# The D x skip term of a hybrid SSD/gMLP layer: diagonal matmuls, or scalar-tensor-tensor adds by VectorE in PSUM

## The chip, the cores and the metric

The kernel runs on the 8 cores of one Trainium2 chip, with no traffic between them. Each core takes half of one prompt stream (4,096 positions) and four of the 32 sample streams (128 positions). The metric is device microseconds of the slowest core, the median of a few executions.

## The reference, cut to what matters

```python
h = rms_norm(x, g_pre) * (1 + scale[:, None]) + shift[:, None]
z, xbc, dt_raw, u, v, gt = split(h @ w_in)
xbc, conv_new = causal_conv(xbc, conv_prev, conv_w, conv_b)     # width 4, then SiLU
xs, bm, cm = split(xbc)
y, ssm_new = ssd_scan(xs, dt, a, bm, cm, ssm_prev)
y = y + d_skip[:, None] * xs                                    # the skip term: one factor per head
ssd_out = y * silu(z)                                           # the gating product
gmlp_out = silu(gt) * u * gmlp_spatial(v_n, w_s, b_s)
mix = concatenate([ssd_out, gmlp_out]) @ w_out
out = x + gate[:, None] * rms_norm(mix, g_post)
```

Per chunk of 128 positions the skip term is 1,024 channels by 128 positions, each channel scaled by the D of its head.

## The kernel before

The work is a hand-written list of steps (`make_plan`), and every engine walks the same list and issues its own part of each step, in that order. Semaphores connect the engines. Part 1 (to about 890 us) runs over 16 super-tiles of 256 positions twice, for the state of the first half (F) and for the gMLP branch of the core's own half (M). Part 2, where the change lies, runs over the core's own 16 super-tiles and the sample tile, in halves: one half handles one chunk of 128 positions. There are 33 chunks, 32 of the prompt and the last of the sample tile. Channels lie on the partitions, positions in columns.

One half of part 2 has these steps, in the order of the list. Step names are those of the code, `c` a position of the loop, lines are those of the profile.

- `xb`/`xa`/`tp`/`sl`, three times: the input projection of two blocks of 128 channels into psX (PE, L889), its last conv tap on ACT into acc (L1191), three further taps by VectorE (DVE) for each of the two blocks, so six instructions (L1425, scalar_tensor_tensor, 128x256, reading psX), then SiLU on ACT (L1213). The next `xb` may start on psX when five of the six taps are done (its second block when all are).
- `o`, four quarters: the output projection into psO (PE, L1084). Quarters 0 and 1 use the gMLP branch (gC), quarters 2 and 3 the gated SSD branch (bufB) of the chunk before; quarter 2 waits for that chunk's `ye`.
- `tx` (PE, transposes, L958), `lx` (DVE: LX L1601, XDD L1603, each 128x1024). XDD frees the psG bank of `tx`, and `cb` takes that bank again.
- `mz` (PE, L1033, into psQ; waits for the `ye` steps of the chunk before), `tb` (L968), `cb` (L1040), `mc` (DVE, mCBT, L1620), `zs` (DVE, ZS, L1610).
- `sg` twice (PE, L1049), `ew` (ACT, L1322), `em` (GpSimd, POOL, EW, L791): the decay matrix of each head group. `ms` and `hu` (PE L999, DVE L1452): the state.
- `oe`: square sum on ACT (L1330), rsqrt on POOL (`small`, L809), tmpo on DVE (L1643), residual sum and store on POOL (L812, L814).
- `z` twice (PE, L855), each followed by one `ym` and one `ye`: `ym` builds four blocks of y in one bank of psQ, `ye` gates them with silu(z) into bufB (DVE, L1631, 128x512).

For each of its four blocks `ym` issues two matmuls with a diagonal matrix (D split into a high and a low bf16 part, L1059), one that transposes ZS into place (L1061), and then eight for the chunk's own positions (L1068). The order at the end of a half and at the start of the next is, on DVE: tmpo, six taps (L1425), `ye` 0, `ye` 1, six taps, LX, XDD, mCBT, six taps, ZS. Two lists are written out as:

```python
add(zv, "z", i, 2 * j)
add(s_, "ym", a, j, 0)
add(s_, "ye", a, j, 0)
add(zv, "z", i, 2 * j + 1)
add(s_, "ym", a, j, 1)
add(s_, "ye", a, j, 1)
conv(p + 2, "sl")
```

At the start of part 2 (step `p2`) DVE builds the two diagonal matrices with four small instructions (L1581 to L1586). A PSUM bank of psG alternates between users (`turn` in `build`); psQ is one pair of banks shared by `mz`, `ms` and `ym`.

Of the kernel before, what the change touches and what calls it, by code (L numbers as in the profile page):

```python
# [7 lines left out]
BF16 = mybir.dt.bfloat16  # L8
AF = mybir.ActivationFunctionType
ALU = mybir.AluOpType  # L10
# [248 lines left out]
def build(nf, nm):  # L259
    assert nf == nm  # L260
    n = nf
# [81 lines left out]
    def q_full_at(step, half=1):  # L343
        return 2 * q_use[step] - 1 + half
# [4 lines left out]
    with ExitStack() as st:  # L349
        def sb(name, shape, dt, where=None):  # L350
            return (where or st).enter_context(nc.sbuf_tensor(name, list(shape), dt))
# [4 lines left out]
        def sem(name):  # L356
            return st.enter_context(nc.semaphore(name))
# [61 lines left out]
        LX = sb("LX", [128, D], BF16)  # L419
        ZS = sb("ZS", [128, D], BF16)  # L420
        tmpo = sb("tmpo", [128, D], F32)
        diagD = [sb("diagD0", [128, 8, 128], BF16), sb("diagD1", [128, 8, 128], BF16)]
        Dsplit = [sb("Dhi", [128, 8], BF16), sb("Dlo", [128, 8], BF16)]
        res = [sb("res0", [128, D], F32), sb("res1", [128, D], F32)]
        Hbf = sb("Hbf", [128, D], BF16)
        GG = [sb("GG0", [128, D], F32), sb("GG1", [128, D], F32)]
# [59 lines left out]
        st_step, vr_done, nmr_done, vg_full, vn_step = (  # L486
            sem(x) for x in ("st_step", "vr_done", "nmr_done", "vg_full", "vn_step"))

        m2_full, ewm_full, diag_ready = (sem(x) for x in ("m2_full", "ewm_full", "diag_ready"))

        ssq2, var2, rstd2, res_sum = (sem(x) for x in ("ssq2", "var2", "rstd2", "res_sum"))

# [327 lines left out]
        def pe_prog(e):  # L820
# [38 lines left out]
            for step in plan:  # L859
# [175 lines left out]
                elif kind == "cb":  # L1035
                    _, s, j = step
                    g = n + s
                    slot = g_take(step)
                    for gr in range(2):
                        r = e.matmul(psG[slot][:, gr * 128:(gr + 1) * 128], lhsT=BC[g % 2][:, gr, j * 128:(j + 1) * 128],  # L1040
                                     rhs=BC[g % 2][:, 2 + gr, j * 128:(j + 1) * 128], start=True, stop=True)
                    r.then_inc(g_full[slot], 1)
                elif kind == "sg":
                    _, s, j, hh = step
                    v = 1 if s == n else 0
                    e.wait_ge(m2_full, 2 * N["m2"][("m2", s, j)] - 1 + hh)
                    for part_ in range(2):
                        slot = g_take(step + (part_,))
                        e.matmul(psG[slot][:, :], lhsT=cmB[:, 2 + 2 * v, :], rhs=M2[:, 8 * hh + 4 * part_:8 * hh + 4 * part_ + 4, :],  # L1049
                                 start=True, stop=True).then_inc(g_full[slot], 1)  # L1050
                elif kind == "ym":
                    _, s, j, hh = step
                    if hh == 0:
                        q_take(q_use[("ym", s, j)])
                        e.wait_ge(q_free, 2 * q_use[("mz", s, j)])
                        e.wait_ge(diag_ready, 4)
                    for i in range(4 * hh, 4 * hh + 4):
                        for part_ in range(2):
                            e.matmul(psQ[:, i * 128:(i + 1) * 128], lhsT=diagD[part_][:, i, :],  # L1059
                                     rhs=A_of(n + s)[:, i, j * 128:(j + 1) * 128], start=(part_ == 0 and i == 4 * hh), stop=False)  # L1060
                        e.matmul(psQ[:, i * 128:(i + 1) * 128], lhsT=ZS[:, i * 128:(i + 1) * 128], rhs=identB,  # L1061
                                 start=False, stop=False)
                    e.wait_ge(ewm_full, N["em"][("em", s, j, hh)])
                    for hl in range(8):
                        h = hh * 8 + hl
                        i, half = h // 2, h % 2
                        o_ = psQ[64 * half:64 * half + 64, i * 128:(i + 1) * 128]
                        r = e.matmul(o_, lhsT=LX[:, h * 64:(h + 1) * 64], rhs=EW[:, h, :], start=False, stop=(hl >= 6),  # L1068
                                     tile_position=(0, 64 * half))
                    r.then_inc(q_full, 1)  # L1070
                elif kind == "o":
                    _, s, j, q = step
                    if q == 0:
                        o_take(o_use[("o", s, j)])
                        if (s, j) == (0, 0):
                            e.wait_ge(d_wout, 64)
                        e.wait_ge(d_gl[s % 2], 16 * (s // 2 + 1))
                    if q == 2:
                        e.wait_ge(q_free, 2 * q_use[("ym", s, j)])
                    for i in range(4):  # L1080
                        kc = (8 + 4 * q + i) % 16
                        src = bufB[s % 3] if kc < 8 else gC[s % 2]
                        for cbk in range(2):
                            r = e.matmul(psO[:, cbk * 512:(cbk + 1) * 512], lhsT=src[:, kc % 8, j * 128:(j + 1) * 128],  # L1084
                                         rhs=wout[:, kc, cbk * 512:(cbk + 1) * 512], start=(kc == 8), stop=(kc == 7))
                    if q == 3:
                        r.then_inc(o_full, 1)
                elif kind == "gt":
                    o_take(o_use[step])
                    for blk in range(8, 12):  # L1090
                        e.wait_ge(d_ada[blk % 4], 16 * (blk // 4 + 1))
                        for kc in range(8):
                            r = e.matmul(psO[0:5, (blk - 8) * 256:(blk - 7) * 256], lhsT=scT[:, kc, :], rhs=ada[blk % 4][:, kc, :],
                                         start=(kc == 0), stop=(kc == 7))
                    r.then_inc(o_full, 1)
                elif kind == "ws" and step[2] == 1:
                    o_take(o_use[step])
                    e.wait_ge(ws_masked, step[1] + 1)
                    for cbk in range(2):
                        r = e.matmul(psO[32:33, cbk * 512:(cbk + 1) * 512], lhsT=cmB[:, 5, 0:1], rhs=WsT[:, cbk * 4:(cbk + 1) * 4, :],  # L1100
                                     start=True, stop=True, tile_position=(0, 32))
                    r.then_inc(o_full, 1)
                elif kind == "ws" and step[2] == 2:
                    o_take(o_use[step])
                    e.wait_ge(d_rows, 64 + 16 * step[1])
                    for gr in range(8):
                        r = e.matmul(psO[:, gr * 128:(gr + 1) * 128], lhsT=rowsA[32:34, gr * 128:(gr + 1) * 128],
                                     rhs=rowsB[32:34, gr, :], start=True, stop=True)
                    r.then_inc(o_full, 1)
                elif kind == "gg":  # L1110
                    for v in range(2):
                        o_take(o_use[step] - 1 + v)
                        if v == 0:
                            e.wait_ge(d_g5, 32)
                        e.matmul(psO[:, 0:512], lhsT=sel5[:, v, :], rhs=GR5[:, 0:512], start=True, stop=True)
                        e.matmul(psO[:, 512:1024], lhsT=sel5[:, v, :], rhs=GR5[:, 512:1024], start=True, stop=True
                                 ).then_inc(o_full, 1)


        def act_prog(e):  # L1120
# [3 lines left out]
            for step in plan:  # L1124
# [68 lines left out]
                elif kind == "sl":  # L1193
# [11 lines left out]
                        b_, n_ = g_use[("tb", g - 2)]  # L1205
                        e.wait_ge(g_full[b_], n_)
                    if t == 0 and g >= n + 2:
                        e.wait_ge(q_full, q_full_at(("ym", g - n - 2, 1)))
                    if t == 4 and g >= n + 2:
                        b_, n_ = g_use[("cb", g - n - 2, 1)]  # L1210
                        e.wait_ge(g_full[b_], n_)
# [120 lines left out]
        def A_of(g):  # L1332
            return bufA0 if g <= n else bufA[(g - n) % 2]
# [7 lines left out]
        def dve_prog(e):  # L1341
# [14 lines left out]
            for step in plan:  # L1356
# [220 lines left out]
                elif kind == "p2":  # L1577
                    e.wait_ge(q_free, 2 * q_use[("ms", n - 1)])
                    e.tensor_scalar(out=H[:], in0=H[:], scalar1=flg, scalar2=None, op0=ALU.mult).then_inc(flagged, 1)
                    part1_over(e)  # L1580
                    e.tensor_copy(out=Dsplit[0][:], in_=Dp).then_inc(diag_ready, 1)  # L1581
                    e.wait_ge(diag_ready, 1)
                    e.tensor_tensor(out=Dsplit[1][:], in0=Dp, in1=Dsplit[0][:], op=ALU.subtract).then_inc(diag_ready, 1)
                    e.wait_ge(diag_ready, 2)
                    for part_ in range(2):
                        e.tensor_tensor(out=diagD[part_][:], in0=Dsplit[part_][:, :, None].to_broadcast([128, 8, 128]),  # L1586
                                        in1=cmB[:, 0, :][:, None, :].to_broadcast([128, 8, 128]), op=ALU.mult
                                        ).then_inc(diag_ready, 1)
                elif kind == "lx":
                    _, s, j = step  # L1590
                    ch = chunk(s, j)
# [31 lines left out]
                elif kind == "ye":  # L1623
                    _, s, j, hh = step
                    js = slice(j * 128, (j + 1) * 128)
                    if hh == 0:
                        b_, n_ = g_use[("z", s, 3)]
                        e.wait_ge(g_free[b_], n_)
                    ih = slice(4 * hh, 4 * hh + 4)
                    e.wait_ge(q_full, q_full_at(("ym", s, j), hh))  # L1630
                    e.tensor_tensor(out=bufB[s % 3][:, ih, js],  # L1631
                                    in0=psQ[:, hh * 512:(hh + 1) * 512].rearrange("p (i l) -> p i l", l=128),
                                    in1=bufB[s % 3][:, ih, js], op=ALU.mult).then_inc(q_free, 1)
# [115 lines left out]
```

## Time and profile before

| what | value |
|---|---|
| time, median of 3 runs | 1684.28 us (1679.6 to 1686.51) |
| the profiled execution | 1679.63 us, of which the span on the slowest core is 1678.1 us |
| spans of the 8 cores | 1656.9 to 1678.1 us |
| busy share of the span: PE, DVE, ACT, POOL | 86%, 61%, 51%, 37% |
| part 2 | about 890 to 1678 us |

A row of the timeline gives the start of a run of equal instructions, the time from the first one's start to the last one's end, engine, line, operation, what is written and read, its shape, and the count; in brackets stands how long the engine was idle before it and what released it. Start to start of consecutive instructions is shorter than the length of one, since the end of one overlaps the next.

### The profile page before, as it was taken

The numbers are of one execution on the slowest core, as the hardware profiler recorded it, in microseconds if no ns is written. First come the engines' busy times: TensorE is split into PE (matmuls) and PEld (weight loads), VectorE is DVE, ScalarE is ACT, GpSimd is POOL, SyncE is SP. The second block draws the span as 40 slices with busy tenths as digits, with TensorE's granted clock in tenths as the row PEclk, the third lists the DMA queues.
The fourth block names the chain that finished last, engine by engine and source line by source line (L and its number), as shares of the span: only waits on it lengthen the run. The fifth ranks groups of instructions, "written<-read, shape, count | busy, mean of one in ns | idle before, by whom it ended". The sixth has DMA issues, their size and how long they took to land.

```text
span 1678.1 us, 34397 instructions; the slowest of 8 cores (1656.9 to 1678.1 us)
## 1 busy us (share of the span) xinstructions
PE 1438.4 (86%) x11958; PEld 1016.9 (61%) x11958; DVE 1025.6 (61%) x2080; ACT 860.5 (51%) x1479; POOL 623.1 (37%) x482
## 2 busy tenths in 40 slices
PE   5657999999999998998854899999999999999773
PEld 2435666666666666676643566666666666666431
DVE  0355757766766777775532476777777777777553
ACT  1244545555555555554431466666666666666530
POOL 1001222222222222222111266666666666666532
PEclk9666999999999999999976799999999999999976
DMA  8993212333333222211123122222222222221113
GB/s 234 194 211 91 77 57 72 101 101 102 89 89 101 77 77 77 76 52 64 38 76 83 39 76 77 76 76 77 77 77 77 76 77 77 76 77 70 58 40 113
DMA packets 78807, 144.82 MB, mean 86 GB/s; under 512 B 9613, under 2 KB 50583, under 8 KB 78639
## 3 DMA queue, kind: packets, MB, share of 16 engines
q1 hardware_dynamic: 59759, 108.50, 19.5%
q0 software_dynamic: 18880, 34.11, 9.7%
q8 instruction: 101, 1.65, 0.4%
q14 instruction: 67, 0.55, 0.1%
HBM read 121.02 MB, written 38.39 MB: 95 GB/s over the span
## 4 chain that ended last, share of the span: by engine, by line
PE 43%; DVE 26%; issue 9%; ACT 6%; POOL 6%; DMA 5%; SPq 3%; DVEq 0%; ACTq 0%; POOLq 0%
DVE acc L1425 12%; PE psX L889 10%; PE psG L855 9%; PE psO L1084 7%; PE psO L912 4%; POOL EW L791 3%; DVE tmpo L1643 2%; DVE ZS L1610 2%; DVE xs L1353 1%; SPq L553 1%; PE psG L958 1%; ACT EW L1322 1%; DMA ada<-w_ada 1%; DVE stats L1483 1%; DMA xin<-xp 1%
## 5 line engine op out<-in xcount | busy, mean ns | idle before, releaser
L1425 DVE SCALAR_TENSOR_TENSOR acc<-psX,smallc,acc 128x256 f32<-128x256 f32 x1056 | 433.1, 476 | 106.8 <-ACT acc L1191 106.8
L889 PE MATMUL psX<-hT,wx 128*128 128x259 bf16 (+1 forms) x2912 | 372.1, 283 | 80.1 <-DVE acc L1425 51.9
L889 PEld LDWEIGHTS psX<-hT,wx 128*128 128x128 bf16 x2912 | 285.8, 101 | 160.5 <-issue 94.0
L1191 ACT ACTIVATE acc<-psX,smallc 128x256 f32<-128x256 f32 (+1 forms) x364 | 198.3, 562 | 323.9 <-PE psX L889 323.5
L791 POOL TENSOR_TENSOR EW<-EW,mCBT 128x1024 bf16<-128x1024 bf16 x66 | 140.5, 2140 | 246.2 <-ACT EW L1322 246.2
L693 POOL TENSOR_TENSOR small<-small,smallc 128x2 f32<-128x2 f32 (+1 forms) x33 | 23.0, 697 | 390.7 <-DVE small L1363 390.7
L855 PE MATMUL psG<-hM,wu 128*128 128x256 bf16 (+1 forms) x1088 | 137.0, 283 | 4.1 <-ACT sgt L1267 2.9
L855 PE MATMUL psG<-hM,wg 128*128 128x256 bf16 (+1 forms) x1088 | 128.1, 272 | 6.3 <-DVE bufC L1473 6.3
L855 PE MATMUL psG<-hT,wz 128*128 128x256 bf16 (+1 forms) x1088 | 128.1, 272 | 0.7 <-ACT bufB L1278 0.4
L1084 PE MATMUL psO<-wout,bufB 128*128 128x512 bf16 x528 | 126.9, 384 | 0.0
L1084 PE MATMUL psO<-wout,gC 128*128 128x512 bf16 x528 | 125.6, 381 | 1.2 <-DVE tmpo L1643 1.2
L780 POOL TENSOR_TENSOR M<-DA,cmB 128x1024 bf16<-128x1024 f32 x66 | 124.0, 1903 | 0.7
L855 PEld LDWEIGHTS psG<-hM,wu 128*128 128x128 bf16 x1088 | 107.3, 103 | 25.6 <-issue 6.7
L912 PE MATMUL psO<-wv,hM 128*128 128x512 bf16 x528 | 120.4, 381 | 0.0
L855 PEld LDWEIGHTS psG<-hM,wg 128*128 128x128 bf16 x1088 | 103.4, 99 | 18.9 <-issue 7.4
L762 POOL TENSOR_TENSOR vhat<-vhat,gvBb 128x1024 bf16<-128x1024 bf16 x33 | 70.5, 2135 | 118.2 <-ACT vhat L1289 118.2
L855 PEld LDWEIGHTS psG<-hT,wz 128*128 128x128 bf16 x1088 | 102.1, 99 | 16.1 <-issue 1.1
L812 POOL TENSOR_TENSOR res<-res,tmpo 128x1024 f32<-128x1024 f32 x33 | 77.7, 2354 | 50.6 <-DVE tmpo L1643 50.6
L1213 ACT ACTIVATE bufA<-acc 128x512 bf16<-128x512 f32 (+1 forms) x132 | 82.1, 622 | 24.9 <-DVE acc L1425 24.2
L1322 ACT ACTIVATE EW<-psG 128x512 bf16<-128x512 f32 x132 | 71.6, 594 | 37.1 <-PE psG L1049 36.7
L1084 PEld LDWEIGHTS psO<-wout,bufB 128*128 128x128 bf16 x528 | 51.0, 99 | 56.4 <-issue 2.9
L912 PEld LDWEIGHTS psO<-wv,hM 128*128 128x128 bf16 x528 | 50.7, 98 | 55.5 <-issue 1.4
(175 smaller groups left out, 2251.4 us busy)
## 6 DMA issues: line engine op xcount, KB each, us to landing
xin<-xp SPq DMA_DIRECT2D x32, 512.0 KB, 4.3
xin<-xc SPq DMA_DIRECT2D x32, 512.0 KB, 4.4
res<-xc SPq DMA_DIRECT2D x32, 512.0 KB, 4.7
yc<-res POOLq DMA_DIRECT2D x32, 512.0 KB, 4.4
ada<-w_ada SPq DMA_DIRECT2D x12, 1024.0 KB, 14.6
ht_scr<-hM SPq DMA_DIRECT2D x16, 512.0 KB, 3.0
gc_scr<-bufC SPq DMA_DIRECT2D x16, 512.0 KB, 2.6
hT<-ht_scr SPq DMA_DIRECT2D x16, 512.0 KB, 4.1
```

What stands on the lines that cost most here:

```text
L762: e.tensor_tensor(out=vhat[j][:], in0=vhat[j][:], in1=gvB[:], op=ALU.mult).then_inc(vg_full, 1)
L780: e.tensor_tensor(out=M2[:, hh * 8:(hh + 1) * 8, :], in0=DA[:, 16 * ch + 8 * hh:16 * ch + 8 * hh + 8][:, :, None].to_broadcast([128, 8, 128]),
L791: e.tensor_tensor(out=EW[:, hh * 8:(hh + 1) * 8, :], in0=EW[:, hh * 8:(hh + 1) * 8, :], in1=mCBT[:, hh:hh + 1, :].to_broadcast([128, 8, 12 ...
L812: e.tensor_tensor(out=res[m % 2][:], in0=res[m % 2][:], in1=tmpo[:], op=ALU.add).then_inc(res_sum, 1)
L855: r = e.matmul(psG[slot][:, c * TS:(c + 1) * TS], lhsT=w_[:, kc, (2 * t + c) * 128:(2 * t + c + 1) * 128], rhs=h[:, kc, c0:c0 + TS], start ...
L889: r = e.matmul(psX[c][:, 0:W], lhsT=wx[:, kc, (2 * t + c) * 128:(2 * t + c + 1) * 128], rhs=hT[g % 2][:, kc, 4:132] if g == 2 * n else hT[ ...
L912: r = e.matmul(psO[:, cbk * 512:(cbk + 1) * 512], lhsT=hM[s % 2][:, kc, j * 128:(j + 1) * 128], rhs=wv[:, kc, cbk * 512:(cbk + 1) * 512], ...
L1084: r = e.matmul(psO[:, cbk * 512:(cbk + 1) * 512], lhsT=src[:, kc % 8, j * 128:(j + 1) * 128], rhs=wout[:, kc, cbk * 512:(cbk + 1) * 512], ...
L1191: e.activation(out=dst, in_=src, func=AF.Identity, scale=cw[:, i, 3:4], bias=cb[:, i:i + 1]).then_inc(acc_full, 1)
L1213: e.activation(out=dst, in_=acc[m % 2][:, :, 0:W], func=AF.Silu).then_inc(conv_out, 1)
L1322: e.activation(out=EW[:, 8 * hh + 4 * part_:8 * hh + 4 * part_ + 4, :], in_=psG[slot][:, :].rearrange("p (h l) -> p h l", h=4), func=AF.Ex ...
L1425: op = e.scalar_tensor_tensor(out=dst, in0=src, scalar=cw[:, i, k:k + 1], in1=dst, op0=ALU.mult, op1=ALU.add)
```

## The change

The diagonal matmuls go, with the matrices they use and the four instructions that build them. Ahead of each gating product DVE adds D x to the four blocks in PSUM, in place, with one scalar_tensor_tensor per block (128x128, x from SBUF in bf16, D as a per-partition scalar from SBUF, y from PSUM and back to PSUM in float32), and waits for the last of them before the product. One wait on ACT (before the first SiLU of a super-tile overwrites the buffer of x) moves from the end of `ym` to the end of `ye`.

```diff
@@ pe_prog, step ym
                     if hh == 0:
                         q_take(q_use[("ym", s, j)])
                         e.wait_ge(q_free, 2 * q_use[("mz", s, j)])
-                        e.wait_ge(diag_ready, 4)
                     for i in range(4 * hh, 4 * hh + 4):
-                        for part_ in range(2):
-                            e.matmul(psQ[:, i * 128:(i + 1) * 128], lhsT=diagD[part_][:, i, :],
-                                     rhs=A_of(n + s)[:, i, j * 128:(j + 1) * 128], start=(part_ == 0 and i == 4 * hh), stop=False)
                         e.matmul(psQ[:, i * 128:(i + 1) * 128], lhsT=ZS[:, i * 128:(i + 1) * 128], rhs=identB,
-                                 start=False, stop=False)
+                                 start=(i == 4 * hh), stop=False)
@@ act_prog, step sl
                     if t == 0 and g >= n + 2:
-                        e.wait_ge(q_full, q_full_at(("ym", g - n - 2, 1)))
+                        e.wait_ge(q_free, 2 * q_use[("ym", g - n - 2, 1)])
@@ dve_prog, step p2
-                    e.tensor_copy(out=Dsplit[0][:], in_=Dp).then_inc(diag_ready, 1)
-                    e.wait_ge(diag_ready, 1)
-                    e.tensor_tensor(out=Dsplit[1][:], in0=Dp, in1=Dsplit[0][:], op=ALU.subtract).then_inc(diag_ready, 1)
-                    e.wait_ge(diag_ready, 2)
-                    for part_ in range(2):
-                        e.tensor_tensor(out=diagD[part_][:], in0=Dsplit[part_][:, :, None].to_broadcast([128, 8, 128]),
-                                        in1=cmB[:, 0, :][:, None, :].to_broadcast([128, 8, 128]), op=ALU.mult
-                                        ).then_inc(diag_ready, 1)
@@ dve_prog, step ye
                     e.wait_ge(q_full, q_full_at(("ym", s, j), hh))
+                    for i in range(4 * hh, 4 * hh + 4):
+                        e.scalar_tensor_tensor(out=psQ[:, i * 128:(i + 1) * 128], in0=A_of(n + s)[:, i, js], scalar=Dp[:, i:i + 1],
+                                               in1=psQ[:, i * 128:(i + 1) * 128], op0=ALU.mult, op1=ALU.add
+                                               ).then_inc(skip_added, 1)
+                    e.wait_ge(skip_added, 4 * N["ye"][step])
                     e.tensor_tensor(out=bufB[s % 3][:, ih, js],
                                     in0=psQ[:, hh * 512:(hh + 1) * 512].rearrange("p (i l) -> p i l", l=128),
                                     in1=bufB[s % 3][:, ih, js], op=ALU.mult).then_inc(q_free, 1)
```

## Rows read from the trace of the kernel before

**Rows 1.** A half: us, PE, PEld, DVE, ACT, POOL busy (x), PEclk, DMA, GB/s.
```profile
1206.51:1227.78 21.27, 20.64 (x175) 14.19 (x173) 14.91 (x28) 13.09 (x21) 13.45 (x10) 1.00 0.14 46
```
**Rows 2.** Timeline of PE, the half from 1204.70 us.
```profile
1204.70 1.96 PE L889 MATMUL psX<-hT,wx 128*128 128x259 bf16 x16 [0.21 <-DVE acc L1425]
...
1210.39 1.96 PE L889 MATMUL psX<-hT,wx 128*128 128x259 bf16 x16
...
1212.73 0.28 PE L1040 MATMUL psG<-BC 128*128 128x128 bf16 x2
...
1221.57 0.28 PE L1059 MATMUL psQ<-bufA,diagD 128*128 128x128 bf16 x2
1221.68 0.22 PE L1061 MATMUL psQ<-cmB,ZS 128*128 128x128 bf16 x1
...
1225.97 1.96 PE L889 MATMUL psX<-hT,wx 128*128 128x259 bf16 x16 [0.36 <-DVE acc L1425]
```
**Rows 3.** Timeline of DVE, the same half.
```profile
1201.31 1.28 DVE L1643 SCALAR_TENSOR_TENSOR tmpo<-psO,small,GG 128x1024 f32<-128x1024 f32 x1 [0.89 <-POOL small L809]
1202.51 2.43 DVE L1425 SCALAR_TENSOR_TENSOR acc<-psX,smallc,acc 128x256 f32<-128x256 f32 x6
1204.87 1.28 DVE L1631 TENSOR_TENSOR bufB<-psQ,bufB 128x512 bf16<-128x512 f32 x2
1206.45 0.48 DVE L1425 SCALAR_TENSOR_TENSOR acc<-psX,smallc,acc 128x256 f32<-128x256 f32 x1 [0.31 <-ACT acc L1191]
1207.35 2.05 DVE L1425 SCALAR_TENSOR_TENSOR acc<-psX,smallc,acc 128x256 f32<-128x256 f32 x5 [0.41 <-ACT acc L1191]
...
1210.45 1.22 DVE L1603 TENSOR_TENSOR XDD<-psG,EX 128x1024 bf16<-128x1024 bf16 x1
1213.11 0.42 DVE L1620 TENSOR_TENSOR mCBT<-psG,cmF 128x256 bf16<-128x256 f32 x1 [1.45 <-PE psG L1040]
```
**Rows 4.** Timeline of POOL from 1217.61 us.
```profile
1217.61 2.13 POOL L791 TENSOR_TENSOR EW<-EW,mCBT 128x1024 bf16<-128x1024 bf16 x1 [5.71 <-ACT EW L1322]
```
**Rows 5.** By tile: the taps of the sample tile, ns min/median/max.
```profile
L1425 DVE SCALAR_TENSOR_TENSOR acc<-XR,smallc,acc x36: 336/343/1984, 1570.7 to 1625.7; 128x128 f32<-128x128 f32 x36
```
**Rows 6.** Timeline of DVE: short taps alone, and a wait of DVE for itself.
```profile
1606.19 1.66 DVE L1425 SCALAR_TENSOR_TENSOR acc<-XR,smallc,acc 128x128 f32<-128x128 f32 x6
...
1639.90 1.22 DVE L1463 TENSOR_TENSOR SH<-SH,psQ 128x1024 f32<-128x1024 f32 x1 [0.17 <-DVE SH L1458]
```
**Rows 7.** Timeline of DVE, the first chunk and the last ones.
```profile
950.44 0.69 DVE L1631 TENSOR_TENSOR bufB<-psQ,bufB 128x512 bf16<-128x512 f32 x1 [2.17 <-PE psQ L1068]
...
1570.71 3.33 DVE L1425 SCALAR_TENSOR_TENSOR acc<-XR,smallc,acc 128x128 f32<-128x128 f32 x6 [4.22 <-POOL XR L800]
...
1597.20 1.28 DVE L1631 TENSOR_TENSOR bufB<-psQ,bufB 128x512 bf16<-128x512 f32 x2
1599.78 3.27 DVE L1425 SCALAR_TENSOR_TENSOR acc<-XR,smallc,acc 128x128 f32<-128x128 f32 x6 [1.30 <-ACT acc L1191]
...
1625.96 1.28 DVE L1631 TENSOR_TENSOR bufB<-psQ,bufB 128x512 bf16<-128x512 f32 x2
...
1657.45 0.69 DVE L1631 TENSOR_TENSOR bufB<-psQ,bufB 128x512 bf16<-128x512 f32 x1
```
**Rows 8.** Timeline of PE, the last chunks.
```profile
1573.92 1.33 PE L889 MATMUL psX<-hT,wx 128*128 128x128 bf16 x11 [3.92 <-DVE acc L1425]
...
1616.73 1.89 PE L1084 MATMUL psO<-wout,gC 128*128 128x512 bf16 x8 [1.24 <-DVE tmpo L1643]
...
1629.65 0.37 PE L1040 MATMUL psG<-BC 128*128 128x128 bf16 x2 [0.67 <-DVE XDD L1603]
...
1662.60 3.62 PE L1084 MATMUL psO<-wout,bufB 128*128 128x512 bf16 x16
```
**Rows 9.** Timeline of POOL: what runs beside the `ye` and tap instructions.
```profile
1206.29 3.75 POOL L780 TENSOR_TENSOR M<-DA,cmB 128x1024 bf16<-128x1024 f32 x2
...
1599.69 1.90 POOL L752 TENSOR_TENSOR H<-H,EX 128x1024 f32<-128x1024 f32 x1
```

More of the change, by code:

```diff
@@ L421, in build @@
         tmpo = sb("tmpo", [128, D], F32)
-        diagD = [sb("diagD0", [128, 8, 128], BF16), sb("diagD1", [128, 8, 128], BF16)]
-        Dsplit = [sb("Dhi", [128, 8], BF16), sb("Dlo", [128, 8], BF16)]
         res = [sb("res0", [128, D], F32), sb("res1", [128, D], F32)]
@@ L487, in build @@
             sem(x) for x in ("st_step", "vr_done", "nmr_done", "vg_full", "vn_step"))
-        m2_full, ewm_full, diag_ready = (sem(x) for x in ("m2_full", "ewm_full", "diag_ready"))
+        m2_full, ewm_full, skip_added = (sem(x) for x in ("m2_full", "ewm_full", "skip_added"))
         ssq2, var2, rstd2, res_sum = (sem(x) for x in ("ssq2", "var2", "rstd2", "res_sum"))
```

## The prediction

> **What bounds the kernel now.** I read the busy time by stretch first, then the timelines of PE and DVE over one half, then the chain of waits, then the ends of part 2. The busy time shows PE at 20.64 of 21.27 us in a half, at a granted clock of 1.00, and DVE at 14.91 [rows 1]. That invites the reading that PE is the bound. The timelines say otherwise. From one half's first xb to the next is 1225.97 - 1204.70 = 21.27 us, and at both ends PE sits idle (0.21 and 0.36 us) until DVE has done its taps [rows 2]. So each half is a closed loop: xb at 1204.70, then PE without a pause through o, tx, o, xb, mz, tb to cb at 1212.73 (8.03 us later) [rows 2]; o quarter 2 and the first sg; ACT's EW; POOL's EW, which starts at 1217.61 after waiting 5.71 us for ACT [rows 4]; POOL's rsqrt; tmpo on DVE, which waited 0.89 us for it [rows 3]; six taps; the next xb. The diagonal matmuls stand in ym, between 1221.57 and the next xb [rows 2], where PE works beside POOL and tmpo and waits at the end anyway. They are not in the loop. Halves with and without a small POOL copy alternate between 21.27 and 21.13 us; I use the slack of this one.
>
> **What is removed.** In a bank, two diagonal matmuls start 0.11 us before the next ZS matmul (1221.57 to 1221.68) [rows 2]; eight such pairs are 0.85 us to a half, at the granted clock 1.00. Over 33 chunks that is 28 us of PE. In a steady half it only lengthens the idle time ahead of xb from about 0.28 to 1.13 us: worth 0. The build of the matrices at the start of part 2 is hidden under the first load of hT: 0. The moved ACT wait is 0 too, since that SiLU comes after taps which DVE issues behind the ye in question.
>
> **What is added.** Eight scalar_tensor_tensor of 128x128 on DVE to a half, ahead of and between the two gating products. The trace has no DVE write to PSUM, so I price from the nearest rows. Six taps of 128x128 alone took 1.66 us with 0.343 us for one [rows 5, 6], so (1.66 - 0.343) / 5 = 0.263 us start to start. From the psX side: six of 128x256 took 2.43 us with one at 0.48, so 0.39 apart, and tmpo (1,024 columns) to the taps is 1.20 us [rows 3]; the slope is (1.20 - 0.39) / 768 = 1.05 ns a column, and 128 columns fewer give 0.256. The product waits for the last add to be complete, not only started: 0.343 plus the 0.17 us that DVE loses when it waits for itself [rows 6]. One ye then costs 3 x 0.263 + 0.343 + 0.17 = 1.30 us more, two cost 2.60.
>
> **What of it is hidden.** The adds stand in front of the next half's taps, LX, XDD, and with that of cb, which needs the bank XDD frees. Three gaps absorb some. Products start 0.60 us apart, so DVE is free at 1204.87 + 1.20 = 1206.07, and the first tap starts at 1206.45: 0.38. That tap occupies 0.39, the next starts at 1207.35: 0.51. XDD ends at 1210.45 + 1.22 = 1211.67, a DVE-to-PE hand-over is 0.14, and cb starts at 1212.73: 0.92 [rows 2, 3]. Together 1.81 us. What is late next is 2.60 - 1.81 = 0.79 us: cb moves from 8.03 to about 8.82 after the half's start, and with it sg, both EW steps, tmpo, the taps and the next xb. On the way xb at 1210.39 is late as well, by 0.46 (its fifth tap would end near 1210.71), but that is made good before cb. The half grows from 21.27 to 22.06 us. No slack is left anywhere behind cb to catch it.
>
> **The sum.** Gating pairs that meet this loop are the 28 between 971.7 and 1544.1 us: 28 x 0.79 = 22.1. The first chunk differs: its ye waits 2.17 us for PE [rows 7], so the adds are covered and the 0.85 us of matmuls are a gain: -0.9. Of the last four chunks' pairs, that at 1565 stands before 4.22 us of idle time: 0. That at 1597.20 has 1.30 us of idle time behind it, then a tap stretched until POOL's 1599.69 instruction ended [rows 7, 9], so the delay left is near 0.2. The one at 1625.96 goes straight into LX, XDD and a cb that waits 0.67 us for it [rows 7, 8]: +2.6. In the last, ye starts behind tmpo at 1657.45 and would end near 1661.3, so output quarter 2 starts at 1661.5, where before PE reached it at 1662.60 through diagonal matmuls at the lower clock [rows 7, 8]: -1.1. Sum 22.1 - 0.9 + 0.2 + 2.6 - 1.1 = +22.9 us, so the profiled execution's 1679.6 would be 1702.5. That execution lay 4.7 below the median of the runs; on the median the forecast is 1684.3 + 22.9 = 1707 us.
>
> **The unknown price, from both sides.** Low: 0.256 start to start, 0.336 for the last, 0.11 for the wait (a short pair in the trace) give 2.43 a half, 0.62 late, 28 x 0.62 = 17, so 1702. A gain is excluded by this price, as DVE work only grows. High: if reading and writing one bank by one instruction cost its columns twice, each add grows by 128 x 1.05 = 0.134 us, the half by 1.07, to 1.86 late: 52 + 5 = 1741. I take 0.263, since DVE's rows cost the same a column whether psX, psO or SBUF is read. The Trainium skill ("VectorE: DVE Perf Modes", the section on the TRN2 errata) charges 58 cycles plus columns for SBUF operands and 120 plus columns where PSUM is read, at 0.96 GHz. By its second form an add is an estimated 0.258 us, by the first 0.194, with which the sum would be near +10; the measured 0.263 holds for taps that touch only SBUF, so the trace speaks against the short form.
>
> **Rivals.**
>
> PE is the bound after all (faster). If the idle time ahead of xb were PE's own pace and not DVE's taps, each half would give back 0.85 us: 33 x 0.85 = 28, so 1656. For it: PE busy 97% of a half. Against it: in this loop PE waits at xb and DVE's release ends it [rows 2]. It would need the adds to cost under 1.81 us. 0.06.
>
> The adds are hidden (no change). If the two ye grew by no more than about 2.0 us, at most 0.2 a half would be left and the sum would be under 8: 1684 to 1692. That needs adds 0.19 us apart or a cheaper wait; no row is that short. 0.09.
>
> Both banks' adds cost more in place (slower still): bound above, 1725 to 1741 for half to all of the double cost. No row shows it; none excludes it. 0.08.
>
> POOL holds the adds up (much slower). One tap with two SBUF tensors took 1.984 us instead of 0.343 while POOL's instruction of 1599.69 (1.90 us) ran [rows 5, 9]. Were the adds held like this, those of ye 1 would stand behind POOL's M instructions until 1210.04 [rows 9], from a start at about 1207.0: some 3 us more a half, 28 x 3 = 84 on top, near 1790. Against it: taps on psX and the gating products, with one SBUF tensor each, run beside POOL at full speed (0.39 us apart between 1207.35 and 1209.40) [rows 3, 9], and an add also has one. 0.03. The Trainium skill ("SBUF — State Buffer", on the shared port pair) says the same: a DVE instruction with two SBUF inputs and a GpSimd one that reads SBUF exclude each other for their whole length. By that rule the adds are free of it; if a per-partition scalar counted as an input, they would not be, and by the psX taps it does not.
>
> The clock. PE's pauses before xb grow to about 1.13 us. After one of 3.92 us the next matmuls ran at the lower level of 1.2 GHz; after one of 1.24 us eight output matmuls took 1.89 us as in any steady half [rows 8]. So I expect 2.4 GHz to hold. Were it to fall, the outcome would lie with the slower ones; I give it no chance of its own.
>
> **How the numbers follow.** The forecast (adds at about 0.26 us, half longer by 0.6 to 1.2 us): 0.74, with 1700 to 1721 as its own range. The others: 0.06, 0.09, 0.08, 0.03. Half a per cent is 8.4 us, about what runs of this kernel can tell from no change. Faster 0.06 (rival 1), same 0.10 (rival 2 and the low tail), slower 0.84. The range starts inside the hidden case at 1693 and reaches into the in-place case at 1726; it leaves out rival 1, most of rival 2, and half or more of the last two.
>
> **What would show it.** The period of a half 22.0 to 22.1 us; a group of 264 scalar_tensor_tensor near 343 ns; before cb a wait of some 0.3 us on XDD, which was none; DVE's idle time before mCBT down from 1.45 to about 0.3; PE's idle time before the half's first xb up to about 1.1; PE busy 19.8 of 22.1 us. If the half is at 21.3 with adds of 0.2 us, the price was wrong; if adds take 0.26 and the half is still 21.3, the loop was wrong. An add near 0.47 us means the in-place cost, one of 2 us means POOL.

## The result and the profile after

The changed kernel is slower. Its median is 1702.59 us against 1681.94 us for the kernel before, four runs each; the ratio is 1.0119, with a 95% interval of 1.0083 to 1.0156. One of the four runs of the changed kernel was disturbed on one die and is left out of the ratio. The profiled execution took 1701.76 us, 22.1 more than the profiled one before (forecast: 22.9 more). On the median the forecast was 1707 us, counted from a median before of 1684.28 us; with its fourth run that median is 1681.94 us, so 2.3 of the 4.4 us between 1707 and 1702.59 are the starting point.

Busy time by stretch of one half in the changed kernel, on a core other than the slowest (columns as in [rows 1]: PE, PEld, DVE, ACT, POOL, granted clock, DMA):

```profile
1211.57:1233.35 21.78, 19.93 (x157) 13.14 (x155) 16.84 (x36) 12.98 (x21) 13.31 (x10) 1.00 0.17 57
```

PE does less (19.93 us where [rows 1] have 20.64), DVE more (16.84 against 14.91), and the clock is still 1.00. The timeline of PE on the slowest core shows where the rest is:

```profile
1209.70 0.39 PE L1055 MATMUL psQ<-cmB,ZS 128*128 128x128 bf16 x4
1210.02 0.41 PE L1062 MATMUL psQ<-EW,LX 128*64 128x128 bf16 x8
1211.57 1.96 PE L887 MATMUL psX<-hT,wx 128*128 128x259 bf16 x16 [1.13 <-DVE acc L1419]
...
1217.58 1.96 PE L887 MATMUL psX<-hT,wx 128*128 128x259 bf16 x16 [0.16 <-DVE acc L1419]
...
1220.24 0.27 PE L1038 MATMUL psG<-BC 128*128 128x128 bf16 x2 [0.15 <-DVE XDD L1589]
```

Four matmuls (L1055) stand where [rows 2] had twelve to a bank. The time they gave back is the wait of 1.13 us ahead of the half's first xb, which was 0.21 and 0.36 [rows 2]. cb (L1038) starts 8.67 us after that xb, where it was 8.03, and what releases it is XDD. In [rows 2] nothing held it.

The timeline of DVE over the same half:

```profile
1208.17 1.28 DVE L1634 SCALAR_TENSOR_TENSOR tmpo<-psO,small,GG 128x1024 f32<-128x1024 f32 x1 [0.91 <-POOL small L807]
1209.38 2.43 DVE L1419 SCALAR_TENSOR_TENSOR acc<-psX,smallc,acc 128x256 f32<-128x256 f32 x6
1211.73 1.12 DVE L1618 SCALAR_TENSOR_TENSOR psQ<-bufA,smallc,psQ 128x128 f32<-128x128 bf16 x4
1212.95 0.69 DVE L1622 TENSOR_TENSOR bufB<-psQ,bufB 128x512 bf16<-128x512 f32 x1
1213.56 1.12 DVE L1618 SCALAR_TENSOR_TENSOR psQ<-bufA,smallc,psQ 128x128 f32<-128x128 bf16 x4
1214.79 0.69 DVE L1622 TENSOR_TENSOR bufB<-psQ,bufB 128x512 bf16<-128x512 f32 x1
1215.39 2.44 DVE L1419 SCALAR_TENSOR_TENSOR acc<-psX,smallc,acc 128x256 f32<-128x256 f32 x6
1217.74 1.22 DVE L1587 TENSOR_TENSOR LX<-psG,DT 128x1024 bf16<-128x1024 bf16 x1
1218.87 1.22 DVE L1589 TENSOR_TENSOR XDD<-psG,EX 128x1024 bf16<-128x1024 bf16 x1
1220.61 0.42 DVE L1606 TENSOR_TENSOR mCBT<-psG,cmF 128x256 bf16<-128x256 f32 x1 [0.53 <-PE psG L1038]
```

From 1208.17 to XDD no row carries an idle time: the gaps of 0.31 and 0.41 us in front of the taps [rows 3] are filled, and the wait for cb fell from 1.45 [rows 3] to 0.53. The two gating products with their adds take 1215.39 - 1211.73 = 3.66 us, from the first add to the first tap behind them, where they took 2 x 0.60 = 1.20: 2.46 us more. The adds as a group (ns min/median/max):

```profile
L1618 DVE SCALAR_TENSOR_TENSOR psQ<-bufA,smallc,psQ x264: 342/348/354, 947.7 to 1681.4; 128x128 f32<-128x128 bf16 x132
```

Over the 26 halves that begin with the tmpo of 968.16 us before and 967.81 us after, the mean half is 21.20 us before and 21.87 us after. Where the time came in can be read by following the same instruction through both timelines (us from the span's start; the slowest cores differ, and part 1 ended 0.70 us later on this one):

| instruction | before | after | later by | of that since the line above | forecast |
|---|---|---|---|---|---|
| first taps of part 2 | 942.69 | 943.39 | 0.70 | | |
| tmpo, first half with one | 968.16 | 967.81 | -0.35 | -1.05 | -0.9 |
| tmpo, 28 halves on | 1561.65 | 1580.21 | 18.56 | +18.91 | +22.1 |
| sample tile, taps 1 | 1570.71 | 1589.28 | 18.57 | 0.0 | 0 |
| taps ahead of the next pair of ye | 1595.60 | 1615.31 | 19.71 | +1.14 | 0 |
| XDD behind that pair | 1604.12 | 1623.82 | 19.70 | 0.0 | +0.2 |
| taps of the third block | 1624.36 | 1644.37 | 20.01 | +0.3 | 0 |
| XDD of the last chunk | 1628.29 | 1650.77 | 22.48 | +2.47 | +2.6 |
| last tmpo ahead of ye | 1656.18 | 1677.59 | 21.41 | -1.07 | 0 |
| output quarter 2, last tile | 1662.60 | 1684.61 | 22.01 | +0.6 | -1.1 |

### The profile page after: what moved, and what is told of

Read it like the earlier page. It is cut to its first block, busy times and chain, and to the rows that moved or that the text cites. A ratio compares the mean times of both kernels' runs of the same rounds, so it can differ in the third digit from the quotient of the medians.

```text
span 1700.1 us, 33632 instructions; the slowest of 8 cores (1682.5 to 1700.1 us)
## 1 busy us (share of the span) xinstructions
PE 1420.5 (84%) x11430; PEld 986.0 (58%) x11430; DVE 1091.3 (64%) x2340; ACT 857.5 (50%) x1479; POOL 622.0 (37%) x482
## 4 chain that ended last, share of the span: by engine, by line
DVE 38%; PE 30%; issue 11%; ACT 6%; POOL 6%; DMA 5%; SPq 3%; DVEq 1%; ACTq 0%; POOLq 0%
DVE acc L1419 16%; PE psG L853 9%; PE psX L887 4%; PE psO L910 4%; DVE psQ L1618 4%; POOL EW L789 3%; DVE tmpo L1634 2%; PE psO L1078 2%; DVE XDD L1589 2%; DVE LX L1587 2%; DVE ZS L1596 2%; DMA ada<-w_ada 2%; SPq L551 2%; ACT EW L1316 1%; DVE xs L1347 1%
## 5 line engine op out<-in xcount | busy, mean ns | idle before, releaser
L853 PEld LDWEIGHTS psG<-hM,wg 128*128 128x128 bf16 x1088 | 103.5, 99 | 18.9 <-issue 7.4
L1467 DVE TENSOR_TENSOR bufC<-psG,sgt 128x512 bf16<-128x512 f32 (+1 forms) x68 | 45.8, 673 | 63.2 <-PE psG L853 61.8
```

The source lines that it names most:

```text
L853: r = e.matmul(psG[slot][:, c * TS:(c + 1) * TS], lhsT=w_[:, kc, (2 * t + c) * 128:(2 * t + c + 1) * 128], rhs=h[:, kc, c0:c0 + TS], start ...
```

## The experiments

They test the loop of the prediction: no diagonal matmul in it, 1.81 us of slack for work put ahead of XDD, and beyond that one microsecond of the half for each of DVE. Each "half" below is the mean of 26 halves from the trace, as above, and each ratio is against the kernel before, run on the same chip.

**Matmuls out, no adds.** The output lacks the term D x.

```diff
-                    for i in range(4 * hh, 4 * hh + 4):
-                        e.scalar_tensor_tensor(out=psQ[...], in0=A_of(n + s)[:, i, js], scalar=Dp[:, i:i + 1], ...)
-                    e.wait_ge(skip_added, 4 * N["ye"][step])
```

> The changed kernel without the adds and their wait: neither the diagonal matmuls nor the adds, so the term D x is left out of the output. Theory (the half is a closed loop of DVE, POOL, ACT and a part of PE that holds no diagonal matmul): the half stays at 21.2 us on average, PE waits 1.1 us ahead of the half's first projection, and the whole differs from the kernel before by -1 to -3 us (the first chunk and the tail). Rival (PE is the bound): the half falls by about 0.6 to 0.85 us to 20.4, and the whole by 17 to 28 us.

Measured: half 21.21 us (before: 21.20), ratio 0.9968 (0.9941 to 0.9996), 1678.57 us. Taking 528 matmuls, by the prediction's count 28 us of PE, away brings nothing in a steady half and 0.3% in all. PE was 97% busy and was not the bound. This settles the first rival. The moved wait on ACT is in this kernel too, so it costs a steady half nothing either.

**Adds on top of the matmuls.** Diagonal matmuls kept, adds put in as well; the term D x is counted twice.

```diff
+                    for i in range(4 * hh, 4 * hh + 4):
+                        e.scalar_tensor_tensor(out=psQ[...], in0=A_of(n + s)[:, i, js], scalar=Dp[:, i:i + 1], ...)
+                    e.wait_ge(skip_added, 4 * N["ye"][step])
```

The semaphore of the adds and the moved wait on ACT, which this kernel also has, are left out of the cut.

> The kernel before with its diagonal matmuls kept, and the adds put in as well (the term D x is counted twice). Theory (only DVE's added work ahead of XDD sets the growth, the removed matmuls give back nothing in a steady half): the half is 21.87 us, as in the changed kernel, the whole 18 to 23 us over the kernel before. Rival (the removal pays for part of the adds): the half is 0.3 to 0.85 us longer than in the changed kernel, the whole 28 to 44 us over the kernel before.

Measured: half 21.87 us, ratio 1.0108 (1.0049 to 1.0166), 1705.03 us. The half is that of the changed kernel to the hundredth. In a steady half the removal pays for none of the adds; the adds alone are the slowdown. The median is 23 us over the kernel before, at the upper end of what was expected.

**Two of the four adds.** The term D x is left out for half of the channels.

```diff
-                    for i in range(4 * hh, 4 * hh + 4):
+                    for i in range(4 * hh, 4 * hh + 2):
...
-                    e.wait_ge(skip_added, 4 * N["ye"][step])
+                    e.wait_ge(skip_added, 2 * N["ye"][step])
```

> The changed kernel with only the first two of the four adds of each gating step (the term D x is left out for half of the channels). Measured, four adds and the wait delay a pair of gating products by 2.46 us; two fewer in each take off 4 x 0.26 = 1.04, which leaves 1.42, under the 1.81 us of slack. Theory (slack of 1.81 us, then one for one): the half is 21.2 us, the whole within 2 us of the kernel before, slightly below. Rival (each add costs its time, no slack): half of the growth is left, 0.33 us a half, the whole near +10 us.

Measured: half 21.20 us, ratio 0.9972 (0.9944 to 1.0001), 1679.55 us. DVE in this kernel:

```profile
966.27 0.60 DVE L1618 SCALAR_TENSOR_TENSOR psQ<-bufA,smallc,psQ 128x128 f32<-128x128 bf16 x2
966.99 0.69 DVE L1622 TENSOR_TENSOR bufB<-psQ,bufB 128x512 bf16<-128x512 f32 x1
967.59 0.60 DVE L1618 SCALAR_TENSOR_TENSOR psQ<-bufA,smallc,psQ 128x128 f32<-128x128 bf16 x2
968.30 0.69 DVE L1622 TENSOR_TENSOR bufB<-psQ,bufB 128x512 bf16<-128x512 f32 x1
968.91 2.43 DVE L1419 SCALAR_TENSOR_TENSOR acc<-psX,smallc,acc 128x256 f32<-128x256 f32 x6
...
974.52 0.42 DVE L1606 TENSOR_TENSOR mCBT<-psG,cmF 128x256 bf16<-128x256 f32 x1 [0.92 <-PE psG L1038]
```

The pair takes 968.91 - 966.27 = 2.64 us, 1.44 more than without adds. The whole of that is hidden: it came out of the gaps ahead of the taps and of the 1.45 us [rows 3] ahead of mCBT, of which 0.92 is left.

**Half-width adds.** The same arithmetic in twice as many instructions.

```diff
+                        for c0 in (0, 64):
+                            e.scalar_tensor_tensor(out=psQ[:, i * 128 + c0:i * 128 + c0 + 64], ...)
...
+                    e.wait_ge(skip_added, 8 * N["ye"][step])
```

> The changed kernel with each 128x128 add split into two of 128x64, same arithmetic. From the rows, 64 columns fewer make an add 0.067 us shorter, so they follow each other at about 0.19 us: eight take 0.5 us more than four, a pair of gating products 1.0 us more. Theory (beyond the slack one for one): the half grows by 1.0 to about 22.9 us, the whole by 28 us over the changed kernel, near 1730 us. Rival (the growth of the changed kernel is the wait of DVE for itself, not the number of instructions): the half stays near 21.9.

Measured: half 22.87 us, 1.66 more than before, ratio 1.0256 (1.016 to 1.0351), 1732.49 us.

```profile
976.02 1.62 DVE L1619 SCALAR_TENSOR_TENSOR psQ<-bufA,smallc,psQ 128x64 f32<-128x64 bf16 x8
977.74 0.69 DVE L1624 TENSOR_TENSOR bufB<-psQ,bufB 128x512 bf16<-128x512 f32 x1
978.35 1.62 DVE L1619 SCALAR_TENSOR_TENSOR psQ<-bufA,smallc,psQ 128x64 f32<-128x64 bf16 x8
980.08 0.69 DVE L1624 TENSOR_TENSOR bufB<-psQ,bufB 128x512 bf16<-128x512 f32 x1
980.68 2.43 DVE L1419 SCALAR_TENSOR_TENSOR acc<-psX,smallc,acc 128x256 f32<-128x256 f32 x6
```

The pair takes 4.66 us, 3.46 more than without adds. With this there are three points on one curve:

| adds per bank | pair longer by | less the slack of 1.81 | half longer by, measured |
|---|---|---|---|
| 2 of 128 columns | 1.44 | none | 0.00 |
| 4 of 128 columns | 2.46 | 0.65 | 0.67 |
| 8 of 64 columns | 3.46 | 1.65 | 1.66 |

A kink at the forecast slack and a slope of one behind it: the slack and the way from adds to half are shown, and with the two kernels above so is the loop. By the two points beyond the kink the slack is 1.79 and 1.80 us.

**Can the room on PE be used?** The first attempt moved one line of the plan, so that sg goes ahead of the third output quarter.

```diff
-            add(o_, "o", c, t, 2)
             add(s_, "zs", a, j)
             add(s_, "sg", a, j, 0)
+            add(o_, "o", c, t, 2)
```

> The changed kernel with one move in PE's order: the third quarter of the output projection (1.73 us) goes behind the first segment-decay matmuls (sg) instead of ahead of them. Nothing else changes. Theory (the closed loop passes from cb through mCBT to sg, and PE has room since the diagonal matmuls are gone): sg starts when mCBT has freed its bank, 0.9 us earlier after cb than now; the half falls from 21.87 to about 21.0 us, the whole to 1676 to 1682, slightly under the kernel before. Rival (the half is bound elsewhere, by DVE in all or by PE's total): the half stays within 0.2 us of 21.87.

> The kernel before with the same move. Theory: the loop would allow 20.4 us, but PE, with the diagonal matmuls, has 20.6 us of work and now waits about 0.7 us between cb and sg: PE becomes the bound, the half is 21.2 to 21.5 us, the whole within -2 to +8 us of the kernel before. Rival (PE was never near its bound): the half falls to 20.4 us and the whole by 20 us or more.

Measured: the changed kernel with the move has a half of 22.04 us, ratio 1.0157 (1.0139 to 1.0175); the kernel before with it a half of 21.71, ratio 1.0105 (1.0087 to 1.0123). Both are slower, and my expectation for both was wrong. The timeline of PE in the version with POOL's product (below) and the same move shows why:

```profile
1218.21 0.28 PE L1050 MATMUL psG<-BC 128*128 128x128 bf16 x2
1219.42 0.59 PE L1059 MATMUL psG<-M,cmB 128*128 128x512 bf16 x2 [0.93 <-ACT Btm L1263]
1219.85 3.62 PE L1090 MATMUL psO<-wout,bufB 128*128 128x512 bf16 x16
1223.30 0.59 PE L1009 MATMUL psQ<-XDD,Btm 128*128 128x512 bf16 x2
1223.73 0.60 PE L1059 MATMUL psG<-M,cmB 128*128 128x512 bf16 x2
```

The first sg comes 1.21 us after cb, where it came 1.84 us after it (1214.57 in the kernel before, cb at 1212.73 [rows 2]). That is 0.63 us earlier and not 0.9, because it is not DVE's mCBT that holds it but a copy on ACT (Btm), for which PE waits 0.93 us. All behind it (two output quarters, ms, the second sg) is late by that wait. The second sg starts 5.52 us after cb; with POOL's product and without the move it is 1221.44 - 1216.58 = 4.86. Its result goes through the second EW on ACT to the second EW on POOL, and on ACT the square sum of `oe` stands behind that EW. The rows of POOL and DVE in the same kernel:

```profile
1225.50 2.12 POOL L801 TENSOR_TENSOR EW<-EW,mCBT 128x1024 bf16<-128x1024 bf16 x1 [0.75 <-ACT EW L1328]
1227.53 0.15 DVE L1642 TENSOR_SCALAR small<-small 128x1 f32<-128x1 f32 x1 [2.31 <-ACT tmpo L1336]
1227.83 0.56 POOL L819 TENSOR_TENSOR small<-small,smallc 128x1 f32<-128x1 f32 x1 [0.21 <-DVE small L1642]
```

The second EW on POOL has a wait that it did not have before (it followed the first without one). It ends at 1227.62, and POOL's rsqrt, which used to follow it at once, still waits 0.21 us for the square sum that comes over ACT and DVE. That path, from the second sg over ACT to rsqrt, now ends last. From cb to rsqrt it is 9.62 us, where it was 1225.78 - 1216.58 = 9.20 without the move: 0.42 more, which is the growth of that half. So a second branch, over ms and the second sg, runs nearly level with the first, and I had worked out only the first. The other two kernels with the move show the same 0.21 us ahead of rsqrt.

**D x by POOL, one add per bank.** The product leaves DVE and goes where an engine has room: POOL forms it right behind `mc` in the plan. The add is one instruction of 128x512.

```diff
+                elif kind == "dx":
...
+                    e.tensor_tensor(out=DX[:], in0=A_of(n + s)[:, :, j * 128:(j + 1) * 128],
+                                    in1=Dp[:, :, None].to_broadcast([128, 8, 128]), op=ALU.mult).then_inc(dx_full, 1)
...
+                    e.tensor_tensor(out=psQ[...], in0=psQ[...], in1=DX[:, ih, :], op=ALU.add).then_inc(skip_added, 1)
+                    e.wait_ge(skip_added, N["ye"][step])
```

> The changed kernel with the product D x formed by POOL (one 128x1024 multiply to float32 in SBUF, in POOL's idle time behind the state decay), and one 128x512 add by DVE per bank in place of four scalar_tensor_tensor. From DVE's rows one add and the wait for it delay a gating product by 0.79 us, a pair by 1.58, under the slack of 1.81. Theory: the half is back at 21.2 us, the whole within -4 to +1 us of the kernel before. Rival (POOL's extra work of about 2 us enters the loop, or holds DVE up): the half is longer than 21.5 us.

> The two together: D x by POOL, one add per bank by DVE, and sg ahead of the third output quarter. Theory: the loop falls to about 20.4 us, PE's work without the diagonal matmuls is 19.8 us plus a wait of about 0.7 us between cb and sg: the half is 20.5 to 20.7 us, the whole 13 to 20 us under the kernel before, 1662 to 1669. Rival (something else, as POOL's total or ACT's order, bounds the half near 21.2): no more than 4 us under the kernel before.

Measured: half 21.23 us, ratio 1.0006 (0.998 to 1.0033), 1683.69 us: no different from the kernel before, and 1.1% under the changed one. With sg moved as well: half 21.70, ratio 1.0097 (1.0075 to 1.0119), 1698.26 us where 1662 to 1669 were expected, a miss for the reason above. POOL's rows in pool_product's half:

```profile
1213.86 1.90 POOL L752 TENSOR_TENSOR H<-H,EX 128x1024 f32<-128x1024 f32 x1
1215.72 1.89 POOL L792 TENSOR_TENSOR DX<-bufA,smallc 128x1024 f32<-128x1024 bf16 x1
1221.46 2.13 POOL L801 TENSOR_TENSOR EW<-EW,mCBT 128x1024 bf16<-128x1024 bf16 x1 [3.86 <-ACT EW L1328]
```

The product of 1.89 us comes out of the 5.71 us that POOL waited in [rows 4]; 3.86 are left. The adds and the products on DVE:

```profile
1208.71 0.69 DVE L1630 TENSOR_TENSOR psQ<-psQ,DX 128x512 f32<-128x512 f32 x1
1209.51 0.69 DVE L1634 TENSOR_TENSOR bufB<-psQ,bufB 128x512 bf16<-128x512 f32 x1
1210.11 0.69 DVE L1630 TENSOR_TENSOR psQ<-psQ,DX 128x512 f32<-128x512 f32 x1
1210.91 0.69 DVE L1634 TENSOR_TENSOR bufB<-psQ,bufB 128x512 bf16<-128x512 f32 x1
1211.52 2.43 DVE L1431 SCALAR_TENSOR_TENSOR acc<-psX,smallc,acc 128x256 f32<-128x256 f32 x6
```

A pair of 2.81 us, 1.61 more than without adds, under the slack.

**The first output quarter ahead of xb.** This uses PE's wait without putting a new one into the loop.

```diff
-            conv(p, "xb", "xa")
             add(o_, "o", c, t, 0)
+            conv(p, "xb", "xa")
```

> D x formed by POOL and added by DVE with one 128x512 add per bank, and PE's first quarter of the output projection ahead of the half's first xb instead of behind it, so that PE works through the 1.1 us in which it waits for the taps. Theory: PE comes to cb earlier, and XDD, which ends 0.2 us before cb could start, becomes the gate: the half falls from 21.2 to 21.0 us, the whole by 5 to 8 us below the kernel before, 1675 to 1678. Rival (the later xb delays the taps and XDD as much): the half stays at 21.2 or grows.

> The changed kernel with the same move of the first output quarter. Theory: there cb already waits for XDD, and all between the taps and XDD is DVE's own work, so PE's order ahead of cb is worth nothing: the half stays at 21.87 us, the whole within 2 us of the changed kernel, about 1702. Rival (PE's order still sets the half): it falls by 0.2 us or more, the whole by 6 us or more.

Measured, with POOL's product: half 21.02 us, ratio 0.9981 (0.9969 to 0.9992), 1679.16 us against 1682.05: the only version with the whole term D x from DVE's adds that beats the kernel before, by 0.2%. The half is as expected, and cb now waits for XDD (0.15 us), which is the gate that was forecast; the whole fell by 2.9 us where 5 to 8 were expected. With the changed kernel: half 21.88 us (21.87 without the move), ratio 1.0136 (1.0117 to 1.0154), nothing gained. PE in the changed kernel with the move:

```profile
1212.00 1.90 PE L1078 MATMUL psO<-wout,gC 128*128 128x512 bf16 x8
1213.73 1.96 PE L887 MATMUL psX<-hT,wx 128*128 128x259 bf16 x16
...
1219.21 1.96 PE L887 MATMUL psX<-hT,wx 128*128 128x259 bf16 x16 [1.35 <-DVE acc L1419]
...
1221.87 0.27 PE L1038 MATMUL psG<-BC 128*128 128x128 bf16 x2 [0.15 <-DVE XDD L1589]
```

PE's wait moved from the first xb to the second (0.16 to 1.35 us), and cb still waits for XDD. Between the taps and XDD everything is DVE's own, so this move has nothing to gain there.

## Why the prediction was right, point by point, and where it was off

- The bound. The loop that PE, DVE, ACT and POOL close over a half was read rightly, and so was that the diagonal matmuls lie outside it: with them out the half stays at 21.2 us, with them kept beside the adds it is 21.87 as without.
- What is removed. Worth 0 in a steady half, as said. Even the wait ahead of xb came out as forecast (1.13 us), and so did the 0.9 us gained in the first chunk (1.05).
- What is added. The adds start (1.12 - 0.348) / 3 = 0.257 us apart (forecast 0.263) and last 0.348 (forecast 0.343). Reading and writing one PSUM bank by one instruction costs nothing extra; the rival of the double cost falls. So does that of POOL: the second four adds of the half above, from 1213.56, ran beside this instruction, and no add of the kernel was longer than 0.354 us. The Trainium skill ("VectorE: DVE Perf Modes", the section on the TRN2 errata) has 120 cycles plus columns at 0.96 GHz for reading PSUM into SBUF, an estimated 0.258 us for 128 columns. The measured 0.257, with the result going back to PSUM, agrees.

```profile
1213.16 3.75 POOL L778 TENSOR_TENSOR M<-DA,cmB 128x1024 bf16<-128x1024 f32 x2
```

- The term that was mis-sized: the wait of DVE for itself. I took 0.17 us from one row; behind the adds it is 1212.95 - 1211.73 - 1.12 = 0.10. With it a gating step costs 1.23 us, not 1.30, the pair 2.46, not 2.60, and the half is late by 0.67, not 0.79. Over 28 halves that is 18.9 us for 22.1, so this term was 3.2 us too high.
- What is hidden. 1.81 us, from three gaps; the three points of the table above bear it out. One of the signs listed did not follow from these gaps: DVE's idle time ahead of mCBT was to fall from 1.45 to about 0.3 us, but taking the third gap off gives 1.45 - 0.92 = 0.53, and 0.53 was measured.
- The tail. Forecast -1.1, measured +0.6. The step that failed is that I let the last output matmuls run at the clock they had before. In the kernel before, PE's clock went back to the upper level at about 1659 us, just as they began; in the changed kernel, without the sixteen diagonal matmuls that stood ahead of them, the sixteen of the gMLP branch ran mostly at the lower level. Busy time in three stretches of 1 us each (PE, PEld, DVE, ACT, POOL, granted clock, DMA, GB/s), first of the changed kernel, then of the kernel before:

```profile
1680.00:1681.00 1.00, 1.00 (x4) 0.38 (x3) 0.99 (x3) 0.00 (x0) 1.00 (x1) 0.50 0.38 152
1682.00:1683.00 1.00, 1.00 (x4) 0.37 (x3) 0.54 (x1) 0.00 (x0) 0.55 (x1) 0.50 0.00 0
1684.00:1685.00 1.00, 1.00 (x6) 0.45 (x5) 0.00 (x0) 0.00 (x0) 0.00 (x0) 1.00 0.37 148
```

```profile
1657.00:1658.00 1.00, 1.00 (x16) 0.83 (x11) 1.00 (x2) 0.00 (x0) 0.39 (x1) 0.50 0.90 221
1659.00:1660.00 1.00, 1.00 (x10) 0.45 (x7) 0.68 (x1) 0.00 (x0) 0.95 (x1) 1.00 0.05 21
1661.00:1662.00 1.00, 1.00 (x7) 0.43 (x5) 0.00 (x0) 0.00 (x0) 0.14 (x1) 1.00 0.30 123
```

On the slowest core those sixteen matmuls took 3.63, 3.63 and 3.90 us in the three kernels with diagonal matmuls, and 4.12 to 5.64 us in the nine without. In the kernel before they began 2.96 us after the start of tmpo, behind the diagonal matmuls; in the changed one 1.53 us after it: 1.43 us gained. They then took 2.01 us longer (5.64 for 3.63), which together is the +0.6. That the clock is the cause is shown by the granted clock. That it came late because the diagonal matmuls were missing is shown by two kernels that differ only by these matmuls and the building of their matrices. On the six cores on which all sixteen are on record they took 3.63 to 3.92 us with the adds on top of the matmuls and 4.13 to 5.64 us in the changed kernel, in one execution of each. How late it comes varies from core to core, and the pause of PE ahead of it varied too (5.91 and 3.04 us on the slowest cores of these two), so how much the missing matmuls add is not shown; in the kernel before, two cores took 4.30 and 4.37 us.
- The sample tile. +1.1 us at 1595 was not forecast: after a pause of 3.93 us, as in [rows 8], eight output matmuls took 3.13 us where they took 2.00, again at the lower level for longer. On the eight cores of the kernel before, the stretch around this pause, from the xb ahead of it to the ms behind it, took 15.61 to 16.78 us, and 15.81 on the core followed here; in the changed kernel it took 16.11 to 17.05, and 16.95 on this core. So most of the 1.1 us is within what cores of one kernel differ by, and whether the change has a part in it stays open. 1.07 us of the other sign came back 40 us later in the same way and in the state's DMAs.
- How near the sum came is in part luck. The steady halves were 3.2 us too high, and three smaller terms 0.5 us too high together (first chunk -1.05 for -0.9, the pair at 1597 0.0 for 0.2, that at 1626 2.47 for 2.6). Against that stand terms that the forecast had at nothing or with the wrong sign: 0.70 us of part 1, which the change does not touch, 1.14 and 0.3 in the sample tile, -1.07 ahead of the last ye, and 1.7 in the tail. So 22.9 became 22.0 at the last output quarter. The direction and the 18.9 us of the steady halves rest on the mechanism and not on this balance.
- The clock in the steady halves. A wait of 1.13 us did not lower it, as forecast.

## What to carry to other kernels

A busy share of 97% does not make an engine the bound: follow one period from an instruction to the same one a period later, note who waits for whom, and ask whether the work to be removed lies in that loop. For work to be added, sum the gaps it can fill before the first instruction that something else waits for; here three gaps of 0.4, 0.5 and 0.9 us made the line between free and one for one. And before moving an instruction on the strength of one branch of the loop, work out the branch that runs level with it.

## What the runs showed of the hardware

- A VectorE scalar_tensor_tensor of 128x128 that reads and writes the same PSUM bank, with one SBUF tensor: 0.257 us start to start, 0.348 us long; of 128x64: 1.62 us for eight with one at 0.28 us, so 0.19 apart. Halving the width saves about a quarter of the time, so the number of instructions is most of the price.
- One tensor_tensor of 128x512 in place in PSUM: 0.69 us, and 0.80 us from its start to that of an instruction that waits for it.
- A VectorE instruction that waits for the one ahead of it starts 0.10 us after that one's end here, where the row I had used showed 0.17 [rows 6].
- A pause of PE of 1.13 us in every half of 21.9 us left the granted clock at the upper level (1.00). Behind pauses of 3.79 us in the kernel before and 3.04 us in the changed one, near the end of part 2, it was at the lower level (0.50), and how long it stayed there differed: the sixteen matmuls of 512 columns that follow the last `ym` took 3.63 and 5.64 us on the slowest cores.
